# Hybrid decoder step on eight cores: the last chunk's tiles in another order, the conv state outputs packed

**Profiler page.** One profiled execution on the slowest core, in us unless ns is written; L12 is line 12 of the kernel. 1 busy time (PEld: TensorE's weight loads), 2 busy tenths in 40 slices (PEclk: granted clock), 3 DMA queues, 4 the chain that ended last, 5 costly groups with the idle time before them and its releaser, 6 DMA issues. The chain is left out here.

```text
span 688.8 us, 13642 instructions; the slowest of 8 cores (676.9 to 688.8 us)
## 1 busy us (share of the span) xinstructions
PE 637.3 (93%) x5573; PEld 592.9 (86%) x5573; DVE 473.1 (69%) x754; ACT 381.5 (55%) x650; POOL 134.4 (20%) x200
## 2 busy tenths in 40 slices
PE   0899999999999999999996889999999999999994
PEld 0788989889898989877994666799999999999994
DVE  4859695969789595963781368487777777774432
ACT  4564937465575737472156477576555555554430
POOL 1451010202010010201010132023333333311121
PEclk9999999999999999999999799999999999999998
DMA  7560303040301304045959624455565655547511
GB/s 200 167 178 28 112 1 138 1 139 1 114 25 28 112 0 141 0 130 177 256 137 125 203 63 137 152 188 178 186 184 180 179 177 175 182 153 236 180 44 62
DMA packets 39446, 87.27 MB, mean 127 GB/s; under 512 B 7300, under 2 KB 19076, under 8 KB 39128
## 3 DMA queue, kind: packets, MB, share of 16 engines
q1 hardware_dynamic: 39384, 86.40, 42.0%
HBM read 76.84 MB, written 9.54 MB: 125 GB/s over the span
## 5 line engine op out<-in xcount | busy, mean ns | idle before, releaser
L1275 PE MATMUL ps<-h_hi,w_hi 128*128 128x256 f32 (+1 forms) x512 | 148.3, 290 | 12.6 <-DVE h_lo L794 6.3
L1275 PE MATMUL ps<-h_hi,s_hi 128*128 128x262 f32 x512 | 146.7, 286 | 2.4 <-DVE s_lo L806 2.4
L1277 PE MATMUL ps<-h_hi,w_lo 128*128 128x256 f32 (+1 forms) x512 | 146.1, 285 | 0.0
L1276 PE MATMUL ps<-h_lo,w_hi 128*128 128x256 f32 (+1 forms) x512 | 145.9, 285 | 0.0
L1277 PE MATMUL ps<-h_hi,s_lo 128*128 128x262 f32 x512 | 145.4, 284 | 0.0
L1276 PE MATMUL ps<-h_lo,s_hi 128*128 128x262 f32 x512 | 145.3, 284 | 0.0
L806 DVE TENSOR_TENSOR s_lo<-w_raw,s_hi 128x1024 fp32r<-128x1024 f32 x88 | 107.8, 1229 | 30.5 <-ACT s_hi L476 30.4
L476 ACT ACTIVATE s_hi<-w_raw 128x1024 fp32r<-128x1024 f32 x88 | 92.3, 1051 | 45.6 <-PE ps L1277 30.6
L1275 PEld LDWEIGHTS ps<-h_hi,w_hi 128*128 128x128 f32 x512 | 98.5, 192 | 16.1 <-DVE h_lo L794 7.3
L1276 PEld LDWEIGHTS ps<-h_lo,w_hi 128*128 128x128 f32 x512 | 99.3, 194 | 0.0
L1275 PEld LDWEIGHTS ps<-h_hi,s_hi 128*128 128x128 f32 x512 | 96.7, 189 | 2.8 <-issue 2.8
(11 more groups left out here) (185 smaller groups left out, 1195.8 us busy)
## 6 DMA issues: line engine op xcount, KB each, us to landing
w_raw<-in_w SPq DMA_DIRECT2D x100, 512.0 KB, 4.2
xT<-in_x_past SPq DMA_DIRECT2D x6, 1024.0 KB, 6.7
keys_of_window<-rot SPq DMA_DIRECT2D x7, 512.0 KB, 4.7
values_of_window<-vst SPq DMA_DIRECT2D x14, 256.0 KB, 5.0
vb<-values_of_window SPq DMA_DIRECT2D x17, 160.0 KB, 3.4
kf<-keys_of_window SPq DMA_DIRECT2D x5, 512.0 KB, 9.6
rope<-in_rope_past SPq DMA_DIRECT2D x7, 256.0 KB, 5.2
ks<-in_cache_k SPq DMA_DIRECT2D x4, 448.0 KB, 12.9
```

Source lines behind the costliest of these rows:

```text
L1275: e.matmul(out, st_hi, mv_hi, start=first, stop=False)
L1276: e.matmul(out, st_hi, mv_lo, start=False, stop=False)
L1277: return e.matmul(out, st_lo, mv_hi, start=False, stop=last)
```

**Starting point.**

| | us |
|---|---|
| three timed runs | 687.73, 693.06, 732.42 (median 693.06) |
| profiled execution | 690.61 |
| its span, slowest core (core 1) | 688.8 |
| spans of the eight cores | 676.9 to 688.8 |
| mean granted TensorE clock, of full speed | 0.983 to 0.989 |
| TensorE busy | 637.3 (93%) |
| VectorE busy | 473.1 (69%) |
| ScalarE busy | 381.5 (55%) |
| GpSimd busy | 134.4 (20%) |

**Computes.**

```python
h = rmsnorm(x, g_mix)
xa, ga, q, k, v = split(h @ w_in)
xc = causal_dwconv(concat(conv_a_hist, xa), conv_a_w, conv_a_b)      # width 4
r, gi = sigmoid(block_diag(xc, w_r, b_r)), sigmoid(block_diag(xc, w_i, b_i))
log_a = -8 * r * softplus(-lam); a = exp(log_a)
hs = scan(h[t] = a[t] * h[t-1] + sqrt(-expm1(2 * log_a)) * gi * xc)
ya = hs * gelu(ga)
yb = combine of three dilated window attentions(rope(q), rope(k), v) # 8 heads of 64
x = x + concat(ya, yb) @ w_out
h = rmsnorm(x, g_ffn)
x = x + (gelu(causal_dwconv(h @ w_gate)) * (h @ w_up)) @ w_down      # d_ff 3072
y = rmsnorm(x, g_final)
# also returned: the last 3 rows ahead of the conv (prompt and sample), hs[-1], k, v, conv state of the FFN
```

**Patch.** The last chunk's order on TensorE becomes recurrence input, values, both recurrence gates, keys, queries, gate branch, with other PSUM banks. ScalarE and VectorE run its conv, gates, decay, root and scan between the key and query steps, ahead of attention; the products with the gate branch, `ya` and its high and low parts move to earlier attention steps. The loads of cached keys and values stand right behind the recurrence input, streamed weights 4 to 6 ahead of the near and far keys, the residual's `x1` load at attention step 5. GpSimd copies the two conv states into one tile, `c_out`, and one store takes the place of two; the host takes it apart. GpSimd's mask copies no longer have its pass over `r_` among them.

```diff
         ks_new = small("ks_new", [P, JT, SS])
+        c_out = small("c_out", [P, 2, JT, HA])
         mtab = small("mtab", [P, ROLLED + STEP2 * N2])
...
         out_stored = sem("own_rows_stored")
-        conv_stored = sem("conv_stored")
+        conv_saved = sem("conv_saved")
...
             load_va(1)
+            e.wait_ge(xa_done, JT * NC)
+            for j in range(JT):
+                e.dma_start(ks[:, j, 0:CACHED], a["cache_k"][:, j]).then_inc(smp_loaded, 16)
+            e.wait_ge(conv_saved, 1)
+            e.dma_start(o["conv_a"], c_out[:]).then_inc(stored, 16)
+            for i in range(JT):
+                part = slice(2 * i, min(2 * i + 2, CACHED // P))
+                e.dma_start(vs[:, part], a["cache_v"][:, part]).then_inc(smp_loaded, 16)
             e.wait_ge(v_done, 2 * LAST + 3)
...
             e.dma_start(o["v"][C:C + SS], vnew[0:SS]).then_inc(out_stored, 16)
+            for n in range(RAW, N_OWN - 1):
+                load_s(n)
...
                 e.dma_start(kf3[:, c], a["k_all"][c]).then_inc(keys_loaded, 16)
-            for n in range(RAW, N_OWN):
-                load_s(n)
+            load_s(N_OWN - 1)
...
             e.wait_ge(roped, 2 * NC + 2)
-            load_va(2)
             for i in range(2):
                 e.dma_start(msk[i][:, DENSE + N2:KEYS], a["mask_far"]).then_inc(msk_far_loaded, 16)
-            e.wait_ge(xa_done, JT * NC)
-            for j in range(JT):
-                e.dma_start(ks[:, j, 0:CACHED], a["cache_k"][:, j]).then_inc(smp_loaded, 16)
-            e.wait_ge(xa_out, NC)
-            e.dma_start(o["p_conv_a"], xe[:, :, C:C + HA]).then_inc(conv_stored, 16)
-            e.dma_start(o["s_conv_a"], xe[:, :, XW:XW + HA]).then_inc(conv_stored, 16)
+            load_va(2)
             for n in range(AT_OUT, AT_OUT + RAW):
                 load_s(n)
-            for i in range(JT):
-                part = slice(2 * i, min(2 * i + 2, CACHED // P))
-                e.dma_start(vs[:, part], a["cache_v"][:, part]).then_inc(smp_loaded, 16)
             for p in range(3, STEP3 + 1):
...
                     load_va(3)
+                if p == 5:
+                    e.wait_ge(ya_done, 3)
+                    e.dma_start(x1[:], a["x_own"]).then_inc(x1_loaded, 16)
+                    e.dma_start(o["lru_h"], h_out[:]).then_inc(stored, 16)
                 if p == 12:
...
                     e.dma_start(o["k_smp"], ks_new[:]).then_inc(stored, 16)
-                if p == 13:
-                    e.wait_ge(ya_done, 3)
-                    e.dma_start(x1[:], a["x_own"]).then_inc(x1_loaded, 16)
-                    e.dma_start(o["lru_h"], h_out[:]).then_inc(stored, 16)
             e.wait_ge(masked, STEP3 - 1)
...
             e.dma_start(o["y"][:, 6:], xg[:, 6:]).then_inc(stored, 16)
-            e.wait_ge(stored, 16 * 7)
+            e.wait_ge(stored, 16 * 8)
             e.wait_ge(out_stored, 48)
-            e.wait_ge(conv_stored, 32)
...
                 for j in range(JT):
-                    src = ps[:, 4 + j, 0:XW] if c == LAST else ps[:, 2 + j // 2, C * (j % 2):C * (j % 2) + C]
+                    src = ps[:, j, 0:XW] if c == LAST else ps[:, 2 + j // 2, C * (j % 2):C * (j % 2) + C]
                     e.activation(r_[:, j, 0:xcols(c)], src, ACT.Sigmoid, bias=lru_v[:, 0, j:j + 1]).then_inc(sig_r, 1)
...
                 if c == LAST:
-                    e.activation(xe[:, :, XW - SS + HA:], ps[:, 4:4 + JT, SMP], ACT.Copy)
-                e.activation(xe[:, :, HA:HA + C], ps[:, 4:4 + JT, OWN] if c == LAST else ps[:, 0:JT, 0:C], ACT.Copy).then_inc(xa_out, 1)
+                    e.activation(xe[:, :, XW - SS + HA:], ps[:, 0:JT, SMP], ACT.Copy)
+                e.activation(xe[:, :, HA:HA + C], ps[:, 0:JT, OWN] if c == LAST else ps[:, 0:JT, 0:C], ACT.Copy).then_inc(xa_out, 1)
...
                     e.wait_ge(roped, m)
-                b = (m % 2) * 2 + (4 if m < 2 * NC else 0)
+                b = (m % 2) * 2 + (0 if m // 2 == LAST else 4)
                 e.activation(raw[:, :, 0:n], ps[:, b:b + 2, 0:n], ACT.Identity, scale=scale).then_inc(raw_out, 1)
...
                         e.wait_ge(v_stored[0], 16 * LAST)
-                    src, dst = ((ps[:, 6], vd[1][:]), (ps[:, 7], vd[2][:]), (ps[0:SS, 2], vnew[0:SS]))[m]
+                    src, dst = ((ps[:, 6], vd[1][:]), (ps[:, 7], vd[2][:]), (ps[0:SS, 5], vnew[0:SS]))[m]
                 else:
...
             decay(LAST - 1)
+            root_of_u(LAST - 1)
+            take_xa(LAST)
+            tap0(LAST)
             take_v(LAST, 0)
-            root_of_u(LAST - 1)
             take_v(LAST, 1)
+            split_xc(LAST)
             take_v(LAST, 2)
+            gates_r(LAST)
+            split_s(0)
+            gates_i(LAST)
+            split_s(1)
+            rate(LAST)
+            decay(LAST)
+            split_s(2)
             take_pair(2 * LAST, W, (k_done, 2 * LAST + 1), 1.0)
-            split_s(0)
-            split_s(1)
+            root_of_u(LAST)
             take_pair(2 * LAST + 1, W, (k_done, 2 * LAST + 2), 1.0)
-            split_s(2)
             split_s(3)
...
             split_s(6)
-            take_xa(LAST)
-            tap0(LAST)
-            split_s(7)
-            split_xc(LAST)
             for j in range(JT):
...
                 e.activation(gl[:, j], ps[:, j, 0:W], ACT.Gelu_apprx_tanh).then_inc(gelu_done, 1)
-            gates_r(LAST)
-            gates_i(LAST)
-            rate(LAST)
+                if j == 0:
+                    split_s(7)
...
-                if i == 2:
-                    decay(LAST)
-                if i == 6:
-                    root_of_u(LAST)
-                if i == 10:
+                if i == 3:
                     e.wait_ge(ya_done, 3)
...
             scan(LAST - 1)
-            keys(LAST, 0)
+            conv(LAST)
+            e.wait_ge(xch_done, NC)
+            e.tensor_tensor(xc_lo[:], xc[:], xc_hi[:].bitcast(F32), ALU.subtract).then_inc(xcl_done, 1)
             split_s(0)
             split_s(1)
+            split_s(2)
+            keys(LAST, 0)
+            rest_of_one(LAST)
+            gated_input(LAST)
+            input_scale(LAST)
             keys(LAST, 1)
-            split_s(2)
             split_s(3)
+            scan_inputs(LAST)
+            scan(LAST)
+            split_s(4)
             queries(0)
-            split_s(4)
             split_s(5)
+            split_s(6)
             queries(1)
-            split_s(6)
-            conv(LAST)
             split_s(7)
-            e.wait_ge(xch_done, NC)
-            e.tensor_tensor(xc_lo[:], xc[:], xc_hi[:].bitcast(F32), ALU.subtract).then_inc(xcl_done, 1)
...
                 if p == 1:
-                    e.wait_ge(conv_stored, 32)
+                    e.wait_ge(conv_saved, 1)
                 n, lo = n_keys(QORDER[p]), first_col(QORDER[p])
...
-                if i == 3:
-                    rest_of_one(LAST)
-                if i == 4:
-                    gated_input(LAST)
-                if i == 5:
-                    input_scale(LAST)
-                if i == 7:
-                    scan_inputs(LAST)
-                if i == 8:
-                    scan(LAST)
                 if i - 1 in EARLY_SPLITS:
                     split_s(AT_OUT + EARLY_SPLITS.index(i - 1))
-                if i == 9:
+                if i == 0:
                     e.wait_ge(gelu_done, JT)
...
                     e.tensor_tensor(ya[:, :, OWN], t_[:, :, 0:C], gl[:, :, OWN], ALU.mult).then_inc(ya_done, 1)
-                if i == 11:
+                if i == 4:
                     e.wait_ge(yhi_done, 1)
...
                 n = xcols(c)
+                if c == LAST:
+                    e.wait_ge(xa_out, NC)
+                    e.tensor_copy(c_out[:, 0], xe[:, :, C:C + HA])
+                    e.tensor_copy(c_out[:, 1], xe[:, :, XW:XW + HA]).then_inc(conv_saved, 1)
                 if c < LAST:
                     split_xc(c)
-                else:
-                    e.wait_ge(roped, 2 * NC + 2)
-                    e.wait_ge(mtab_loaded, 16)
-                    for p in range(7):
-                        roll_mask(p)
                 e.wait_ge(m_done, c + 1)
...
                     e.memset(qb[:], 0.0).then_inc(qb_zeroed, 1)
-            for p in range(7, STEP3):
+            e.wait_ge(roped, 2 * NC + 2)
+            e.wait_ge(mtab_loaded, 16)
+            for p in range(STEP3):
                 roll_mask(p)
...
                         e.wait_ge(w0_lo, t + 1)
-                    elif c == LAST:
-                        if first == 0:
-                            e.wait_ge(raw_out, 2 * NC)
-                        elif j < 2:
-                            e.wait_ge(sig_i, JT * c)
-                        else:
-                            e.wait_ge(v_out, 2 * c + 2)
+                    elif c == LAST and first:
+                        e.wait_ge(sig_r, JT * c + j + 1)
                     elif first == 0:
...
                         s = slice(j * P, j * P + P)
```

(36 more changed lines are left out.)

**Forecast.** TensorE, busy 93% of the span, was taken as the bound. Gains of 3.7 (idle), 2.4 (vb), 3 (clock) and 2 us (query weight), 11 us, less 4.4 gave about 6.6 off 690.6: 684 us, range 676 to 692.

**Outcome.** The kernel now needs 0.71% less time.

The median of 12 runs after the change is 685.2 us, beside 691.27 us for the kernel before over all of its runs on that chip; the ratio of the times is 0.9929 (95% interval 0.9913 to 0.9945), 4.9 us less (0.0071 x 690). Ratios leave out the runs in which one die ran at a lower clock than the other; the medians hold them. The profiled execution took 685.55 us, its slowest core (core 7) 683.8 us.

A forecast was written before the change was run, and what follows sets the result against it.

The forecast's parts named there:

- The cached loads: In attention: cached values no longer queue ahead of the vb loads, so the 2.4 us wait for one should go.
- the first exponential: At attention's start: the 4.4 us wait for it stays, and loses the second gate product that filled 1.4 us.
- the recurrence: Among the products: 3 us allowed for its input's chain and the last gate tile's weight, split last on a fuller VectorE.
- the early loads might hold back the first scores by 10 us: Strongest opposite case: early 3.6 MB cached loads and later far keys delay streamed weights or first scores 10 us or more; 695 us.
- The step that failed: In attention, 402 to 426 us: with the last chunk's recurrence moved under key and query products, 3.7 us of idle goes.
- the last gate weight: Among the products: loaded behind the far keys and split last on VectorE; shares a 3 us allowance with the input chain.
- The 2 us that the forecast took off for a query weight: At 324 to 330 us: of TensorE's 2.2 us idle by waits for a split query weight, 2 us should go.
- The forecast's 3 us of clock gained in attention: From 360 to 426 us: mean granted clock 0.90 loses about 5 us of pace, of which 3 come back.

**Why the forecast held in the sum and not in its account.**

The forecast was 684 us, range 676 to 692, most likely within 2%; measured were 685.2 us and a ratio of 0.9929, 4.9 us less where 6.6 were forecast. The sum held, and by luck: its terms were far off in opposite directions. The cached loads and the first exponential gave more than forecast, and the recurrence cost more.

**The main cause of the gain: the cached keys and values are loaded early.** The 3.6 MB are issued right behind the recurrence input's product, which now comes first and frees their place, instead of among the output weights, just ahead of the loads of `vb`, the 160 KB of strided values that the fourth and later attention tiles need. With those loads alone put back to their old place in SyncE's queue the kernel took 1.0025 of the time before, in place of 0.9929: 0.0096 x 689, 6.6 us, more than the whole gain. On core 0 TensorE then waited 6.0 us for one vb load; the slowest took 13.7 us from issue to landing (6.7 after the change, on core 7), and the granted clock was 0.77 and 0.66 around the gap. As means over cores 0 to 5, attention took 68.1 us in place of 62.7, with 4.5 us of waits for vb in place of 1.6. The forecast had this term as the 2.4 us wait of the profile before. That sized it by a kernel whose attention started slowly: the vb load was issued 9.5 us behind the last cached values there. With the new order alone, cached loads late, the first tiles are quicker and the load was issued 1.4 us behind them, and the wait was 5.5 us. The forecast also feared that the early loads might hold back the first scores by 10 us. The first scores did come 10 us later, but not by the loads: with these put back they came at 373.1 us, with the whole change at 373.9.

**The step that failed: that the recurrence, moved out of attention, is where the gain lies, and that its new place costs 3 us.** The forecast took 3.7 us of idle time of attention off for decay, root, scan and GpSimd's pass. The size was about right: with these steps put back, and all else of the change kept, attention from first scores to last transpose back took 67.4 us in place of 62.7 (means over cores 0 to 5), so the move saves 4.7 us there. But TensorE's waits for the low part of a streamed weight fell from 8.0 us to 1.5, the first scores came at 361.7 us in place of 373.9, and the kernel took 0.9851 of the time before, in place of 0.9929. So that move costs 0.0078, 5.4 us net, and is the part of the change that slows the kernel. The forecast named the risk, VectorE with the recurrence on top, but allowed 3 us for it and the conv chain together, where the first scores came 12.2 us later, and it looked at the last gate weight; the waits came at the fourth weight (5.8 us on core 7) and the next ones. The longer waits are 6.5 of the 12.2 us. Another 3.6 us is an estimate for the clock: from 342 to 372 us it was 0.83 (core 7), and TensorE was busy 21.21 us. The rest is not accounted for. The 2 us that the forecast took off for a query weight were lost with them: that kind of wait grew from 2.2 to 8.0 us.

**What bounds those products is how much work VectorE has there, as far as the runs show.** From 342 to 372 us (core 7) it is busy 27.25 of 30 us, with splits, rotations and the recurrence, of which some 8 us are recurrence (344.5 to 348.1 and 353.8 to 358.4 us in its timeline). In the 40 us from 334 to 374 VectorE is busy 30.97 and TensorE 31.21. With the recurrence back in attention VectorE is busy 24.3 of the 40 us from 324 to 364 (core 3), and TensorE 38.4 of them: it waits for little. With the splits of the fourth and fifth weight put ahead of the recurrence, the 5.8 us wait went and one of 11.1 us took its place two weights later; the ratio was 0.9953, no better. No other order was tried. Under attention, where VectorE is busy 40.87 of 82 us in the kernel before, the same work costs 4.7 us.

**The 4.4 us wait for the first exponential went.** The forecast had it stay; it is 0.8 us, 3.6 us that the sum did not have. Before, the timeline of ScalarE has the last chunk's sigmoids and tanh, with a 1.28 us table load on each side, from 364.95 to 374.18 us, ahead of the exponential. These now run among the products, and `gelu` alone is left ahead of the exponential. In the kernel with only the conv states packed the wait is still 4.4 us, and in all kernels with the new order 0.8 or 0.9. The Trainium skill, in "ScalarE: Activation LUTs" (What ACT_TABLE_LOAD costs), gives a table load as about 1283 ns; this trace's 1.28 us agrees.

**A wait that the forecast did not see** was the second mask, which VectorE held back until 377.34 us for the two stores of conv states (issued at 358 us, landed 18 us later). Packing them moved the mask to 370.04 us, but alone it gave 0.9981 (0.9945 to 1.0017), which can't be told from nothing.

**The order of TensorE alone gives nothing** (1.0002, with loads and recurrence where they were before): the wait for the first exponential is 3.5 us shorter, and the wait for vb 3.3 us longer (1.0 to 4.3, means over cores 0 to 5). It is what makes the early loads possible, as their place is freed by the recurrence input's weights. In these traces the clock went with TensorE's gaps: it was 1.00 from 324 to 438 us when the recurrence was back in attention and the loads early (core 3), and 0.57 behind the 5.8 us wait after the change. The forecast's 3 us of clock gained in attention came (0.92 to 0.97 there, some 3.5 us of 69.46), and about as much was given back among the products, by the estimate above.

What stays open: whether the two moves interact at all (the late loads cost 0.0151 with the recurrence in attention and 0.0096 without, a difference within what the intervals allow), how much the conv packing counts in the new order, where it was not tried apart, and what the streamed weights loaded ahead of the far keys do, which no kernel took back.

**What to carry to other kernels.**

Ask of a piece of work not only what waits for it where it stands, but how full its engine is where it goes: 8 us of VectorE work that cost attention 5 us held up by 12 us the products, which leave VectorE no room. Where a small load is waited for, look at what is queued ahead of it and whether that can be issued when its place comes free, and expect that the wait can grow as the stages ahead of it get faster (here from 1.0 to 4.3 us). If a changed order in a full queue leaves the sum of waits no smaller, as here, the engine's work is the likely bound; moving it away is what took the waits off.

**What the runs showed of the hardware.**

In the two kernels with late cached loads the slowest 160 KB load of a core took 10.6 to 14.2 us from issue to landing, over 16 cores. On core 0 of the one with the recurrence among the products it stood behind 5.7 MB (cached keys 1.8, weights 2.1, cached values 1.8 MB) issued in the 9 us before, while the 16 engines moved some 410 GB/s; the least and the median of that load there were 2.2 and 3.8 us. With the cached loads early the slowest took 4.6 to 8.4 us. Two stores of 6 KB each in the kernel before, issued right behind 1.8 MB of loads and ahead of four weights, took 17.7 and 18.5 us; the packed one, issued when little was queued, 1.4 us (in the kernel with the cached loads back; 6.8 after the change, where it is issued right behind the cached keys).

After the change (core 7), the granted clock was 0.57 in the 6 us behind a gap of 5.8 us without a matmul, and 0.72 in the 6 us behind one of 2.6 us. With two splits put ahead of the recurrence (core 4) it was 0.50 in the last 6 us of a gap of 11.1 us and 0.57 in the 6 us behind it; 0.50 is the lower of the two levels, 1.2 GHz.
